# HGRN stage: values projected in every head, the forget gates' chain at their own last projection, and mLSTM's first loads ahead of the last store

### What is the reference?

```python
def _hgrn_scan(q, k, v, logf, S):
    """S_t = diag(f_t) S_{t-1} + k_t v_t^T (k = 1 - f), o_t = S_t^T q_t."""
    ...
def _hgrn_gates(f_pre, lb):
    fp = f_pre.astype(jnp.float32)
    logf = jnp.log(lb + (1.0 - lb) * jax.nn.sigmoid(fp))
    k = (1.0 - lb) * jax.nn.sigmoid(-fp)
    return logf, k
def _hgrn_branch(seg_c, seg_l, lb, gain, dtype):
    ...
        qh = hd(jax.nn.silu(q.astype(f32)))
        vh = hd(i)
        lf_f, k_f = _hgrn_gates(f[..., :H_K], lb[0])
        lf_b, k_b = _hgrn_gates(f[..., H_K:], lb[1])
    ...
    hc, hl = _bidir_scan(_hgrn_scan, cf, cb, lf, lbw, init)
    def out(h, g):
        ...
        return (_head_rms(h, gain, H_HEADS) * jax.nn.silu(g.astype(f32))).astype(dtype)
    return out(hc, gc), _to_row_major(out(hl, gl))
def _token_mix(xc, xl, w_in, b_in, m_gain, lb, h_gain, proj_m, proj_h, w_out, need_ctx):
    seg_c = _split_proj(xc @ w_in + b_in)
    seg_l = _split_proj(xl @ w_in + b_in)
    hm_c, hm_l = _mlstm_branch(seg_c[0:6], seg_l[0:6], m_gain, xl.dtype)
    hh_c, hh_l = _hgrn_branch(seg_c[6:10], seg_l[6:10], lb, h_gain, xl.dtype)
    def merge(hm, hh, gm, gh):
        return (jax.nn.sigmoid(gm) * (hm @ proj_m) + jax.nn.sigmoid(gh) * (hh @ proj_h)) @ w_out
    ...
```

### Which lines change?

The list gives each of heads 0 to 5 three value projections in slots 10 to 12, so the value weight of heads 2 to 7 is loaded and split twice, once for each head that uses it. The next head's query weight is split in slot 1 as before, a value weight's half-use in slot 6, and the forget weight two heads on in slot 10 instead of 11. The forget gates' sigmoids, logarithms, key scaling and scans follow part 5; the query's and output gate's follow part 9. Head 0's projections take another order, with the value split after part 0. The store of head 7's output moves behind the first two mLSTM value loads. The reload of the mixed latents follows part 9 of head 7. In the merge, one weight split goes ahead of the norm. A scratch buffer `yc` has another place.

```diff
--- before.py
+++ after.py
@@ -470,7 +470,7 @@
     qt = rows(al("qt", 4 * TL), 4)
     after_qt = len(held)
     mn = [None, None] + AT
-    yc = [z[:, 256 * i:256 * i + 256] for z in SB for i in range(2)][0:3]
+    yc = [DD[0]["kn"][:, 256 * i:256 * i + 256] for i in range(3)]
     BR = XC[:, 0:1024]
     KS = XC[:, 1024:1792]
     EB = [X[:, 1024 * i:1024 * i + 1024] for i in range(4)]
@@ -1239,7 +1239,7 @@
     rowsB = sig("xm_back", 16)
     brL = sig("brow", 16)
     hg_hi, mg_hi = ring(HGW), ring(MGW)
-    HGK = [("whf", 0, 2048), ("whqg", 0, 2048), ("whv", 0, 2048), ("whf", 1, 2048)]
+    HGK = [("whf", 0, 2048), ("whqg", 0, 2048), ("whv", 0, 2048, 0), ("whf", 1, 2048)]
 
     def dve_norm(e, w, name, src, n_k, gain, rs, dst, done):
         w.wait_ge(*statA.at(name, "exp"))
@@ -1288,9 +1288,13 @@
 
     LEAD = 2
 
+    def value_key(u, i):
+
+        return ("whv", u, 2048, i // 3 if u else 0)
+
     def hgrn_items():
 
-        out = [("fill", 0, p) for p in range(6)] + [("split", ("whv", 0, 2048))] + [("fill", 0, p) for p in range(6, 10)]
+        out = [("fill", 0, 0), ("split", value_key(0, 0))] + [("fill", 0, p) for p in (1, 3, 4, 6, 7, 8, 9, 2, 5)]
         out += [("split", ("whf", 1, 2048))] + [("v", 0, i) for i in range(6)] + [("prep", 0, n) for n in range(LEAD)]
         for h in range(8):
             for i in range(14):
@@ -1299,15 +1303,15 @@
                                                         10: [(1, 2)]}.get(i, [])]
                 fill = [("fill", h + 1, i)] if i < 10 and h < 7 else []
                 out += fill if i < 9 else []
-                if i >= 8 and h in (0, 2, 4):
-                    out.append(("v", h // 2 + 1, i - 8))
+                if i in (10, 11, 12) and h < 6:
+                    out.append(("v", h // 2 + 1, 3 * (h % 2) + i - 10))
                 if i == 1 and h < 7:
                     out.append(("split", ("whqg", h + 1, 2048)))
-                if i == 6 and h in (0, 2, 4):
-                    out.append(("split", ("whv", h // 2 + 1, 2048)))
-                if i == 11 and h < 6:
+                if i == 6 and h < 6:
+                    out.append(("split", value_key(h // 2 + 1, 3 * (h % 2))))
+                if i == 10 and h < 6:
                     out.append(("split", ("whf", h + 2, 2048)))
-                out += {(6, 11): [("split", ("wgate", 0, 1024))], (6, 13): [("rows", 0), ("rows", 1)],
+                out += {(6, 10): [("split", ("wgate", 0, 1024))], (6, 13): [("rows", 0), ("rows", 1)],
                         (7, 0): [("rows", 2), ("rows", 3)], (7, 1): [("split", ("wmq", 0, 2048))],
                         (7, 6): [("split", ("wmq", 1, 2048))]}.get((h, i), [])
                 out += [("early", n) for n in {(7, 2): [0], (7, 3): [1], (7, 4): [2], (7, 6): [3], (7, 8): [4],
@@ -1346,11 +1350,14 @@
     def sp_hgrn(e, w):
         def get(name, i):
             key = (name, i, 2048)
+            get_key(key)
+
+        def get_key(key):
             ap = slots.take(w, key)
-            e.dma_start(ap, dr[name][i]).then_inc(*landed[slots.of[(key,)]].of(key))
+            e.dma_start(ap, dr[key[0]][key[1]]).then_inc(*landed[slots.of[(key,)]].of(key))
 
         for key in HGK:
-            get(*key[0:2])
+            get_key(key)
         w.wait_ge(*nmV.at("mx", KT - 1))
         e.dma_start(xsave, X).then_inc(*saveL.of("x"))
         w.wait_ge(*nlV.at("mc", KT - 1))
@@ -1362,8 +1369,8 @@
                 h, p = a
                 if p == 0 and h:
                     get("whqg", h)
-                    if h % 2 and h < 6:
-                        get("whv", h // 2 + 1)
+                    if h < 7:
+                        get_key(value_key((h + 1) // 2, 3 * ((h + 1) % 2)))
                     if h < 7:
                         get("whf", h + 1)
                 if p == 5:
@@ -1372,21 +1379,24 @@
                         load(e, w, ("wgate", 0, 1024), (mlP, "gate", 512))
                 if p == 9:
                     slots.give((("whqg", h, 2048),), (fP, h, "gs", "l"))
+                if p == 9 and h == 7:
+                    w.wait_ge(*fP.at(7, "gs", "l"))
+                    w.wait_ge(*vP.at(3, 5))
+                    w.wait_ge(*rowsL.at("x"))
+                    e.dma_start(XMF, xmsave).then_inc(*rowsB.of("x"))
+                    for u in range(2):
+                        load(e, w, ("wmq", u, 2048), (mlP, "q", 2 * u + 1))
             elif item == "v":
                 u, i = a
-                if i == 5:
-                    slots.give((("whv", u, 2048),), (vP, u, 5))
-            elif item == "split" and a[0][0] == "wgate":
-                w.wait_ge(*fP.at(7, "gs", "l"))
-                w.wait_ge(*vP.at(3, 5))
-                w.wait_ge(*rowsL.at("x"))
-                e.dma_start(XMF, xmsave).then_inc(*rowsB.of("x"))
-                for u in range(2):
-                    load(e, w, ("wmq", u, 2048), (mlP, "q", 2 * u + 1))
+                if i == 5 or i == 2 and u:
+                    slots.give((value_key(u, i),), (vP, u, i))
             elif item == "out" and a[1] == 1:
-                h = a[0]
-                w.wait_ge(*oV.at(h, "t"))
-                e.dma_start(hhsave[:, 512 * h:512 * h + 512], OS[h % 2]).then_inc(*osL[h % 2].of(h))
+                if a[0] < 7:
+                    save_out(e, w, a[0])
+
+    def save_out(e, w, h):
+        w.wait_ge(*oV.at(h, "t"))
+        e.dma_start(hhsave[:, 512 * h:512 * h + 512], OS[h % 2]).then_inc(*osL[h % 2].of(h))
 
     osL = [sig(f"hg_out_saved{i}", 16) for i in range(2)]
 
@@ -1440,9 +1450,9 @@
                 h, p = a
                 name, half_, which, dst, part = FILL[p]
                 z = HD[h % 2]
-                if p in (5, 9):
-                    key = (name, h, 2048)
-                    hg_hi.give((key,), (fP, h, dst, which))
+                if h == 0 and p in (0, 5) or h and p in (5, 9):
+                    key = ("whqg" if p in (0, 9) else "whf", h, 2048)
+                    hg_hi.give((key,), (fP, h, *(("gs", "l") if p in (0, 9) else ("b1", "c"))))
                 if part == 0:
                     continue
                 if h == 1 and p == 1:
@@ -1458,29 +1468,30 @@
                     w.wait_ge(*oV.at(h - 2, "t"))
                 e.activation(z[dst][:, o:o + T], banks("fill", h, dst, which)[:, 0:T], ACT.Identity,
                              bias=bias).then_inc(*fA.of(h, dst, which))
-                if p < 9:
-                    continue
-                w.wait_ge(*fA.at(h, "b1", "c"))
-                if h >= 2:
-                    w.wait_ge(*oV.at(h - 2, "t"))
-                for j in range(2):
-                    e.activation(z[f"k{j}"], z[f"b{j}"], ACT.Sigmoid, scale=-1.0).then_inc(*fA.of(h, "k", j))
-                    w.wait_ge(*fA.at(h, "k", j))
-                    e.activation(z[f"b{j}"], z[f"b{j}"], ACT.Sigmoid).then_inc(*fA.of(h, "b", j))
-                if h >= 2:
-                    w.wait_ge(*oV.at(h - 2, "t"))
-                w.wait_ge(*fA.at(h, "gs", "l"))
-                e.activation(SB[0], z["q"], ACT.Sigmoid).then_inc(*fA.of(h, "sq"))
-                e.activation(SB[1], z["gs"], ACT.Sigmoid).then_inc(*fA.of(h, "sg"))
-                w.wait_ge(*fA.at(h, "b", 1))
-                for j in range(2):
-                    e.activation(z[f"b{j}"], z[f"b{j}"], ACT.Ln, scale=olb[:, j, h:h + 1],
-                                 bias=lb[:, j, h:h + 1]).then_inc(*fA.of(h, "ln", j))
-                logs(e)
+                if p == 5:
+                    w.wait_ge(*fA.at(h, "b1", "c"))
+                    if h >= 2:
+                        w.wait_ge(*eV.at(h - 2, 6, "k", 1))
+                        w.wait_ge(*stV.at(h - 2, 1, "k"))
+                        w.wait_ge(*pP.at("d", h - 2))
+                    for j in range(2):
+                        e.activation(z[f"k{j}"], z[f"b{j}"], ACT.Sigmoid, scale=-1.0).then_inc(*fA.of(h, "k", j))
+                        w.wait_ge(*fA.at(h, "k", j))
+                        e.activation(z[f"b{j}"], z[f"b{j}"], ACT.Sigmoid).then_inc(*fA.of(h, "b", j))
+                    w.wait_ge(*fA.at(h, "b", 1))
+                    for j in range(2):
+                        e.activation(z[f"b{j}"], z[f"b{j}"], ACT.Ln, scale=olb[:, j, h:h + 1],
+                                     bias=lb[:, j, h:h + 1]).then_inc(*fA.of(h, "ln", j))
+                    logs(e)
+                if p == 9:
+                    w.wait_ge(*fA.at(h, "gs", "l"))
+                    e.activation(SB[0], z["q"], ACT.Sigmoid).then_inc(*fA.of(h, "sq"))
+                    e.activation(SB[1], z["gs"], ACT.Sigmoid).then_inc(*fA.of(h, "sg"))
+                    logs(e)
             elif item == "split":
                 split_hi1(e, w, a[0], hg_hi)
-            elif item == "v" and a[1] == 5:
-                hg_hi.give((("whv", a[0], 2048),), (vP, a[0], 5))
+            elif item == "v" and (a[1] == 5 or a[1] == 2 and a[0]):
+                hg_hi.give((value_key(*a),), (vP, *a))
```

(24 more changed lines are left out.)

### Where does the old version spend its time?

How to read it: one execution, slowest core, us unless ns; L and a number is a source line. 1 busy time by engine, 2 the same in 40 slices (tenths; PEclk the granted TensorE clock), 3 DMA queues, 4 the chain that set the end, 5 groups by cost and what they waited for, 6 DMA issues and landing times.

```text
span 2947.9 us, 32953 instructions
## 1 busy us (share of the span) xinstructions
PE 2710.9 (92%) x13552; PEld 2200.0 (75%) x13552; DVE 1571.2 (53%) x2301; ACT 1020.5 (35%) x1531; POOL 561.7 (19%) x506
## 2 busy tenths in 40 slices
PE   7999999989898876989899999999788898999998
PEld 4888888878787765975788778888575554488786
DVE  4764545366666675447542454543526875343444
ACT  4212111254554552224432343433321333252433
POOL 0101010115444352000000022320003442020111
PEclk8999999999998988999999999999987779999999
DMA  7454445221111111120132233332211111222221
GB/s 282 165 194 171 171 178 192 110 108 43 47 60 37 33 68 53 51 86 1 43 125 90 99 143 135 132 129 108 81 45 68 52 57 67 86 86 100 93 91 45
DMA packets 44501, 289.49 MB, mean 98 GB/s; under 512 B 4928, under 2 KB 4928, under 8 KB 17856
## 3 DMA queue, kind: packets, MB, share of 16 engines
q1 hardware_dynamic: 42048, 276.91, 25.3%
q10 hardware_dynamic: 2304, 10.49, 0.9%
HBM read 268.50 MB, written 18.87 MB: 97 GB/s over the span
## 4 chain that ended last, share of the span: by engine, by line
PE 81%; DVE 12%; ACT 4%; issue 2%; POOL 1%; DMA 1%; SPq 0%; DVEq 0%; POOLq 0%; ACTq 0%
PE ps L308 80%; DVE wl L909 1%; POOL tb L2810 1%; DVE hd L1544 1%; DVE wb L2917 1%; DVE wb L2921 0%; DMA x<-in_x 0%; ACT hd L1469 0%; ACT hd L1467 0%; DVE hd L1546 0%; PE ps L2984 0%; ACT L1467 0%; DVE q L673 0%; DVE small L2876 0%; DVE nb L2013 0%
## 5 line engine op out<-in xcount | busy, mean ns | idle before, releaser
L308 PE MATMUL ps<-xs,wh 128*128 128x512 f32 (+1 forms) x2816 | 784.4, 365 | 13.6 <-DVE xs L943 13.6
L308 PEld LDWEIGHTS ps<-xs,wh 128*128 128x128 f32 x2816 | 507.6, 190 | 98.6 <-issue 15.6
L308 PE MATMUL ps<-xs,wl 128*128 128x512 f32 (+1 forms) x1408 | 512.5, 364 | 0.0
L308 PE MATMUL ps<-h,wh 128*128 128x512 f32 (+1 forms) x1408 | 391.1, 364 | 7.9 <-POOL h L1141 7.9
L893 DVE TENSOR_TENSOR wl<-w,wh 128x2048 fp32r<-128x2048 f32 (+4 forms) x114 | 246.9, 2167 | 256.1 <-ACT wh L887 255.9
L887 ACT ACTIVATE wh<-w 128x2048 fp32r<-128x2048 f32 (+4 forms) x114 | 203.9, 1789 | 302.3 <-PE ps L308 271.9
L308 PEld LDWEIGHTS ps<-xs,wl 128*128 128x128 f32 x1408 | 266.9, 190 | 42.3
L308 PE MATMUL ps<-x1h,wh 128*128 128x512 f32 x584 | 242.7, 416 | 60.4 <-DVE wl L909 51.1
L308 PEld LDWEIGHTS ps<-h,wh 128*128 128x128 f32 x1408 | 253.4, 189 | 51.2 <-POOL h L1141 9.6
L308 PE MATMUL ps<-h,wl 128*128 128x512 f32 (+1 forms) x704 | 255.8, 363 | 0.0
L308 PE MATMUL ps<-x1lr,wh 128*128 128x512 f32 x584 | 238.8, 409 | 0.0
(11 more groups left out here) (435 smaller groups left out, 4745.7 us busy)
## 6 DMA issues: line engine op xcount, KB each, us to landing
w<-in_adat SPq DMA_DIRECT2D x52, 1024.0 KB, 4.9
w<-in_f1i SPq DMA_DIRECT2D x22, 1024.0 KB, 6.5
w<-in_f2i SPq DMA_DIRECT2D x22, 1024.0 KB, 4.8
w<-in_f3i SPq DMA_DIRECT2D x22, 1024.0 KB, 4.7
s_tables<-t ACTq DMA_DIRECT2D x16, 640.0 KB, 3.0
cs<-s_tables SPq DMA_DIRECT2D x16, 640.0 KB, 3.9
w<-in_ada SPq DMA_DIRECT2D x8, 1024.0 KB, 8.9
w<-in_whf SPq DMA_DIRECT2D x8, 1024.0 KB, 4.8
```

The costliest lines, as they stand in the source:

```text
L308: return e.matmul(out, l, r, start=st, stop=sp)
```

### How fast was the old version?

| what | value |
|---|---|
| time, median of 3 (lowest, highest) | 2953.91 us (2952.56, 2954.86) |
| profiled execution, its time and its span | 2950.07 us, 2947.9 us |
| PE, DVE, ACT, POOL busy, share of the span | 92%, 53%, 35%, 19% |
| mean granted TensorE clock | 0.943 |

### What happened to the run time?

The kernel now needs 1.5% less time.

The changed kernel takes 2908.83 us (median of 4, 2907.87 to 2909.65); the kernel before took 2953.23 us beside it. The ratio is 0.9852, 95% interval 0.9835 to 0.9869: about 44 us less. The profiled spans are 2947.9 us before and 2907.0 us after, 40.9 us apart.

A forecast was written before the change was run, and what follows sets the result against it. The prediction took TensorE to bound the HGRN stage. Its terms, 53 - 38 + 5 + 9 + 14 + 2 = 45 us, and some 5 us of clock gave 2904 us, with 2872 to 2930 us holding it 8 times in 10.

The forecast's parts named there:

- boundaries of heads 0 to 5: Where HGRN heads meet: TensorE's waits behind the gate chain on VectorE should go, about 53 us off.
- mid-head waits: Middle of each of seven heads: backward state's transposes wait 5 to 6 us for their input, about 38 us on.
- first value split: Before the heads: the first value split goes ahead of the context projections, about 5 us off.
- boundary after head 6: After head 6: only a short chain is kept at this boundary, about 9 us off.
- first mLSTM weight: Start of mLSTM: no wait for the last store; load, two splits and part of the output chain leave the path, about 14 us.
- mLSTM's projections to the end, merge included: After the start of mLSTM: the forecast named only the merge here, perhaps 2 us off.
- clock: TensorE's clock: shorter gaps should lose less of it, some 5 us more off.

### Why was the prediction right, and where a term missed?

**The main cause.** The kernel got faster because TensorE no longer waits where heads meet. Before, after each of heads 0 to 5 it stood still behind VectorE, where the split of the next head's forget weight follows the chain of sigmoids, logarithms and scans that began only when all projections had landed. That was 14.6 us each after heads 1, 3 and 5, and 2.7 to 3.6 us after heads 0, 2 and 4: 53.3 us in all. After, it is nothing. I forecast 53 us. After the even heads only 0.4 to 1.4 us was for the split, though I counted them as such; the other 2.27 us each was for a product that VectorE had not yet taken over, behind the same chain.

Most of these 53 us were not kept. Moving the chain early put 44.2 us of new waits in mid-head, so with the 9.7 us won after head 6 the net around the heads is 18.8 us of the 40.9 us. The rest is the store's place (8.3 us), the order in head 0 (4.7 us), less time at the lower clock (6.5 us) and what follows the start of mLSTM (2.7 us).

It takes both halves of the change to clear the boundaries. With the values in every head and the chain left late, six boundary waits of 6.9 us remained (41.1 us) and the kernel took 2915.6 us, which is already some 35 us below the kernel before. With the chain alone moved, the kernel took 2965.3 us, 15 us above it. Together they took 2908.8 us. So the early chain loses time alone and is worth only about 7 us with the values behind it. The values without the change's other parts were not run.

**The chain is moved, not shortened.** I said the early chain would cost 5 to 6 us in the middle of each of seven heads, because the transposes of the backward state stand 8.5 us of matmuls behind the projection and their input some 14 us. The trace has 8.4 us and 14.7 us, a wait of 6.32 us seven times, 44.2 us against my 38. With the late chain these waits were absent; with the chain alone moved, in the kernel before, they were there to the same 44.2 us. That is why an edit that removes 76 us of waits (53.3, 4.7, 9.7 and 8.3) moved the time by 1.5%. The cause of this cost is the order on VectorE, not a lack of its time. With the backward state a slot or two later and one level's factors issued ahead of the chain, the waits at the transposes fell from 44.2 to 8.2 us and the kernel took 2869.6 us with the same VectorE work (1579.5 against 1577.1 us busy).

**The smaller terms.** The terms of the sum beside what the spans show:

| term | forecast, us | measured, us |
|---|---|---|
| boundaries of heads 0 to 5 | 53 off | 53.3 off |
| mid-head waits | 38 on | 44.2 on |
| first value split (4.69 us wait gone) | 5 off | 4.7 off |
| boundary after head 6 (17.3 us to 7.6 us of waits) | 9 off | 9.7 off |
| first mLSTM weight (13.9 us to 5.6 us) | 14 off | 8.3 off |
| mLSTM's projections to the end, merge included | 2 off | 2.7 off |
| clock (TensorE busy 478.8 us to 472.2 us up to there) | 5 off | 6.5 off |
| sum | 50 off | 41.0 off, of 40.9 |

The two large misses, 6.2 us in mid-head and 5.7 us at the first mLSTM weight, point the same way, so the forecast gain was about 9 us too large. The 2 us for the merge and the 5 us for the clock were guesses without a working. That they came out near is in part luck: the stretch from mLSTM's first projection to the end, 2.7 us shorter here, took 1763.4 to 1767.4 us in five kernels with the merge's edit and 1768.8 and 1771.1 us in two without it, so one trace does not fix the term to better than a few us.

**The step that missed.** I took the whole load, both splits and part of the output chain off the path at the start of mLSTM, 14 us. The load and the high split left it. The low split did not: it stands on VectorE behind head 7's last output product, and TensorE still waits 5.6 us. With the store alone put back ahead of the loads, that wait was 14.5 us and the span 9.3 us longer. I had looked at the queue that issues the load, but not at the engine that splits.

**The clock.** The clock term rests on the granted clock. Before, it was 0.66 of full speed from 780 to 800 us, around a wait of 14.6 us. After, in the stretch 760 to 780 us, right behind a mid-head wait of 6.3 us, it is 0.92. The first 512-column matmuls behind that wait take 0.63 us and the later ones 0.40 us, so the clock falls to its lower level of 1.2 GHz in a wait of 6.3 us too. The work done at that level is little less: it rises at 762.68, 2.6 us after work resumes, against 793.94, 3.2 us after, in the kernel before. So seven new waits kept much of the clock's cost, and the gain was 6.5 us. The Trainium skill's page "TensorE: Matmul & The Clock Gate", Part 1, says that "the default state is throttled, and activity releases the throttle", which the trace agrees with. In the kernel of 2869.6 us, with waits of 1.4 us, the stretches 740 to 760 and 760 to 780 us have a granted clock of 1.00: these waits cost only themselves. With waits of 2.66 us, when the backward state alone was later, both stretches had 0.96.

### What carries over to other kernels?

When a serial chain is moved earlier, follow what stands behind it on each in-order engine, in the new place as in the old. The consumer that TensorE reaches first sets the new wait, and here it could be issued ahead of the chain at almost no cost in work (VectorE busy 1579.5 us against 1577.1 us). An earlier chain can be worth less than nothing alone (15 us lost here) and little with filler matmuls behind it (7 us won), so try the parts of a change apart before giving one the credit. A load moved ahead of a store only counts up to the next engine that handles the data.

### What did the runs show that was not expected?

- Moving the chain alone cost 15 us (2965.34 us against 2950.31 us), although it cut the waits after heads 1, 3 and 5 from 14.6 us to 6.3 us each. It added 44.2 us of waits in mid-head, and in head 0 the value split fell behind the chain, 14.39 us of waiting for 4.69 us.
- Removing one wait uncovered the next two. The later backward state removed 44.2 us of waits and left 18.6 us and 12.8 us in their place, a gain of only about 10 us. A level's factors issued one slot earlier then brought 25 to 29 us more, and 12.9 us of that is TensorE's busy time for the same matmuls: once waits were down to 1.4 us, its clock no longer fell in these heads.
